# Turning rotated heads by fp32r products with an fp32r identity in a hybrid attention encoder

## The diff under test

The four transposes of a block become four ordinary matrix products of the same operands' fp32r values with an fp32r copy of the identity. ScalarE makes that copy once, behind the second token tile's rounding, and waits there for the identity's transfer; TensorE's wait for the identity now counts this copy too. The copy takes 512 bytes of each partition that were free.

```diff
         idn = place("idn", [P, P], F32, 0)
+        idn_r = place("idn_r", [P, P], F32R, 4.375)
...
                 for h in range(4):
-                    tr = pe.transpose(bank(4 + r % 2)[:, h * P:h * P + n], ktok[r % 2][0:n, h].rearrange("p a d -> p (a d)").bitcast(F32), idn[0:n, 0:n])
+                    tr = pe.matmul(bank(4 + r % 2)[:, h * P:h * P + n], ktok[r % 2][0:n, h].rearrange("p a d -> p (a d)"), idn_r[0:n, 0:n], start=True, stop=True)
                 tr.then_inc(s_tr, 1)
...
                 if i == 2:
-                    pe.wait_ge(s_idn, 16)
+                    pe.wait_ge(s_idn, 17)
                 if i >= 2 and KIND[i - 2] in ROTARY:
                     transpose_heads(i - 2)
...
                 for h in range(4):
-                    tr = pe.transpose(bank(6 + m % 2)[0:HB, h * P:h * P + n], qh[m % Q_BUFS][0:n, h].bitcast(F32), idn[0:n, 0:n])
+                    tr = pe.matmul(bank(6 + m % 2)[0:HB, h * P:h * P + n], qh[m % Q_BUFS][0:n, h], idn_r[0:n, 0:n], start=True, stop=True)
                 tr.then_inc(s_qbt, 1)
...
             first_x_split(1, s_xt0)
             w_hi_split(0, 2, NK)
             x_split(1)
+            act.wait_ge(s_idn, 16)
+            act.copy(idn_r[:], idn[:]).then_inc(s_idn, 1)
             row_squares(0)
             x_split(2)
```

## What the kernel has to compute

```python
hn = rmsnorm(x, g_attn)
qa, ka, va, c_q, c_kv, k_rope = split(hn @ w_in)
qa, ka = rope(qa), rope(ka)                       # (1024, 8, 64)
o_a = dilated_attention(qa, ka, va)               # windows (128,1), (512,4), (2048,16), merged
qb = rmsnorm(c_q, g_q_lora) @ w_uq                # (1024, 8, 64 + 32), rope on the last 32
kv = rmsnorm(c_kv, g_kv_lora) @ w_ukv             # keys 64, values 64 of each head
o_b = softmax([q_nope, rope(q_rot)] @ [k_nope, rope(k_rope)].T * 96 ** -0.5) @ v_b
x = x + concat(rmsnorm(o_a, g_out_a), rmsnorm(o_b, g_out_b)) @ w_o
u = depthwise_conv(rmsnorm(x, g_ffn) @ w_up, w_conv) + b_conv
x = x + (silu(u[:, :F]) * u[:, F:]) @ w_down      # F = 2816
y = rmsnorm(x, g_final)
```

## The kernel as it stood

| what | before |
|---|---|
| time, median of 3 runs (us) | 551.41 (551.24 to 565.9) |
| profiled execution, its time / span of its slowest core (us) | 550.53 / 548.7 |
| spans of the 8 cores (us) | 545.5 to 548.7 |
| granted clock of the cores | 0.987 to 0.997 |
| TensorE busy | 517.9 us, 94% |
| TensorE weight loads busy | 461.0 us, 84% |
| VectorE busy | 359.3 us, 65% |
| ScalarE busy | 290.2 us, 53% |
| GpSimd busy | 196.0 us, 36% |
| share of the chain that ended last: TensorE / VectorE / ScalarE / DMA | 76% / 9% / 8% / 2% |
| turns of `ktok` (line 691) | 88, median 272 ns, from 25.9 to 116.5 us |
| turns of `qh` (line 847) | 24, median 272 ns, from 230.2 to 237.1 us |

### Its profile

One profiled execution on the slowest core, in us unless ns is written; L12 is line 12 of the kernel. 1 busy time (PEld: TensorE's weight loads), 2 busy tenths in 40 slices (PEclk: granted clock), 3 DMA queues, 4 the chain that ended last, 5 costly groups with the idle time before them and its releaser, 6 DMA issues.

```text
span 548.7 us, 9366 instructions; the slowest of 8 cores (545.5 to 548.7 us)
## 1 busy us (share of the span) xinstructions
PE 517.9 (94%) x3762; PEld 461.0 (84%) x3762; DVE 359.3 (65%) x544; ACT 290.2 (53%) x536; POOL 196.0 (36%) x144
## 2 busy tenths in 40 slices
PE   3999899999999999999999999989999999999993
PEld 3898899999998666777677779989999999999992
DVE  3546663667665455598365179878778778778784
ACT  4677654481114554576344657564644645645554
POOL 0011320200203321000003325577677676676662
PEclk9999999999998999999999999999999999999997
DMA  8983504230202004301200286043544535546412
GB/s 226 312 248 117 147 0 145 87 93 1 78 1 99 1 2 87 72 0 47 108 0 1 78 274 226 12 182 124 222 176 171 231 136 210 190 156 229 154 40 76
DMA packets 15165, 65.29 MB, mean 119 GB/s; under 512 B 1800, under 2 KB 2568, under 8 KB 11410
## 3 DMA queue, kind: packets, MB, share of 16 engines
q1 hardware_dynamic: 15122, 64.69, 35.3%
HBM read 61.51 MB, written 1.05 MB: 114 GB/s over the span
## 4 chain that ended last, share of the span: by engine, by line
PE 76%; DVE 9%; ACT 8%; DMA 2%; issue 2%; SPq 1%; POOL 0%; ACTq 0%; DVEq 0%
PE pair L930 22%; PE pair L743 14%; PE pair L680 12%; PE pair L1000 11%; PE pair L778 5%; PE pair L901 4%; PE pair L697 4%; PE pair L788 3%; DMA sina<-in_sin_a 2%; ACT xtok L1040 1%; DVE pair L1427 1%; ACT w_hi L1026 1%; PE pair L711 1%; DVE on L1574 1%; PE pair L691 1%
## 5 line engine op out<-in xcount | busy, mean ns | idle before, releaser
L743 PE MATMUL pair<-w_hi,at_hi 128*128 128x256 f32 (+1 forms) x328 | 100.4, 306 | 10.5 <-DVE w_lo L1324 8.9
L743 PE MATMUL pair<-w_hi,at_lo 128*128 128x256 f32 (+1 forms) x328 | 97.6, 298 | 0.0
L743 PE MATMUL pair<-w_lo,at_hi 128*128 128x256 f32 (+1 forms) x328 | 97.6, 298 | 0.0
L930 PE MATMUL pair<-xn_hi,wu_hi 128*128 128x258 f32 x336 | 95.4, 284 | 2.2 <-DVE wu_lo L1522 1.5
L930 PE MATMUL pair<-xn_hi,wu_lo 128*128 128x258 f32 x336 | 95.3, 283 | 0.0
L930 PE MATMUL pair<-xn_lo,wu_hi 128*128 128x258 f32 x336 | 94.9, 282 | 0.0
L636 POOL TENSOR_TENSOR wu_lo<-wu_st,wu_hi 128x1024 fp32r<-128x1024 f32 x22 | 74.2, 3374 | 48.1 <-ACT wu_hi L1242 48.1
L743 PEld LDWEIGHTS pair<-w_hi,at_hi 128*128 128x128 f32 x328 | 62.8, 191 | 13.9 <-issue 8.5
L1526 DVE TENSOR_TENSOR wd_lo<-wd_st,wd_hi 128x1024 fp32r<-128x1024 f32 x22 | 68.6, 3117 | 2.4 <-ACT wd_hi L1246 1.8
L930 PEld LDWEIGHTS pair<-xn_hi,wu_hi 128*128 128x128 f32 x336 | 63.5, 189 | 3.9 <-DVE wu_lo L1522 1.7
L930 PEld LDWEIGHTS pair<-xn_lo,wu_hi 128*128 128x128 f32 x336 | 63.6, 189 | 0.7
(11 more groups left out here) (215 smaller groups left out, 1202.1 us busy)
## 6 DMA issues: line engine op xcount, KB each, us to landing
wu_st<-in_w_up SPq DMA_DIRECT2D x22, 1024.0 KB, 7.0
wd_st<-in_w_down SPq DMA_DIRECT2D x22, 512.0 KB, 4.8
w_st<-in_w_in SPq DMA_DIRECT2D x12, 512.0 KB, 6.0
xtok<-in_xr SPq DMA_DIRECT2D x8, 512.0 KB, 5.5
wo_st<-in_w_o SPq DMA_DIRECT2D x4, 1024.0 KB, 7.6
xst<-in_xt SPq DMA_DIRECT2D x7, 512.0 KB, 10.5
w_st<-in_w_in SPq DMA_DIRECT2D x4, 416.0 KB, 7.9
kb_hi<-krt_hi SPq DMA_DIRECT2D x2, 528.0 KB
```

The costliest lines, as they stand in the source:

```text
L743: mm = pe.matmul(dst, lhs, rhs, start=(k == 0 and m == 0), stop=(k == NK - 1 and m == 2))
L930: mm = pe.matmul(dst, lhs, rhs, start=(k == 0 and m == 0), stop=(k == NK - 1 and m == 2))
```

## Timing with the edit

The kernel needs nearly the same time, 0.24% more.

The changed kernel takes 551.86 us (median of 18 runs) beside 550.71 us for the kernel before (18 runs on the same chip). The ratio is 1.0024, 95% interval [1.0016, 1.0031]: about 1.3 us slower, small but measured. One execution of each kernel was slow (565.9 and 565.8 us; in the second, two cores had a granted clock of 0.93), and the ratio is taken without these two. It was forecast slower, by 9 us.

The account below looks back on a forecast made before the run. Rotary work was taken to bound until 61 us, then gapless TensorE to about 116 us and in mixer B's query block; 7.2 us, about 1 us and 0.8 us summed to +9 us, 560.0 us, range 549.5 to 562.5.

Parts of the forecast that it names:

- The 8.2 us that the forecast put on the turning of the heads: Input projection and mixer B: fp32r turns dearer than transposes, 7.2 us on 17 full blocks, about 1 us on seven earlier.
- The price of a narrow fp32r product: Blocks of four turns: 128-column fp32r products, shown by no row, take between about 0.27 and 0.86 us a block, now 0.44.
- the dear end: Blocks of four turns: each 128-column fp32r product priced like a float32 product, 0.21 us, 0.86 a block, adding 0.42 us.
- The cheap end: Blocks of four turns: one column a cycle, about 0.27 us; 13 blocks give back 2.2 us, less 0.8, kernel 550.0 us.
- The 7.2 us that this term put on 17 full blocks: 13 full blocks from 61 us on and 4 in mixer B: 0.42 us more each, 7.2 us.
- the 1 us for the seven earlier ones: Seven blocks before 61 us: some of the dearer turns is hidden, about 1 us remains.
- the bracket: Turns with 128 moving columns: two bounds, four at 0.86 us (float32 price) or about 0.27 us (one column a cycle).
- the prediction's last sentence on rivals, at 552 us: Turns of the heads: a turn held at its present pace by the weight load would give 552 us; no separate chance.
- The term for ScalarE's stop: ScalarE ahead of the table scaling: waits for the identity until 18.0 us; idle 1.31 us absorbs part, 0.8 us stays.
- What bounds the first stretch: Input projection up to 61 us: rotary work sets the pace; TensorE still waits 0.76 us for the rotated heads.

## Afterwards

### Why the prediction was wrong

The prediction gave 560 us, range 549.5 to 562.5, and said within 2%. The measured 551.86 us lies in the range, and the sign was right, but of the 9 us that it forecast about 1.3 came. What came is mainly ScalarE's stop for the identity: with nothing but the wait and the copy added to the kernel before, 1.1 us were lost. The 8.2 us that the forecast put on the turning of the heads, done in blocks of four turns, did not come; with the copy put where ScalarE idles, the turns cost 0.4 us.

**The price of a narrow fp32r product failed.** The prediction noted that all fp32r products of this kernel move 256 columns or more, put a turn of 128 columns between a float32 product (0.21 us each, 0.86 a block) and the pace of the wide fp32r products (0.27 a block), and judged the dear end likelier. No row bore that out. (The cheap end was also a little high: 256 columns in 0.12 us make 0.06 for 128 and 0.24 a block.) A block costs 0.45 us, beside 0.44 with the transposes. The 7.2 us that this term put on 17 full blocks do not exist, nor does the 1 us for the seven earlier ones: with the copy put later, the stretch from the scaling of the cosine table to the 8th block took 40.98 us, as before the change. The cheap end is not what happened either. In a kernel with four extra fp32r products ahead of each full block, those with 64 stationary and 128 moved columns took 0.07 us each, so the moved columns alone would allow it, but those with 128 stationary and only 64 moved columns took 0.11 us, as a whole turn does and as the two-row blocks do, which move two. What was missing from the bracket is the weight load as a pace of its own; it stood only in the prediction's last sentence on rivals, at 552 us. That the kernel came out there is in part luck: the load's pace equals that of the transposes only at 128 stationary columns (at mixer B's 96 it is 0.09 beside 0.11 us a turn), and the 552 were counted from 551.4 us, the median of three runs, where 18 give 550.71.

The load goes by its columns: 0.11 us for 128, 0.09 for the 96 of mixer B, and no more than 0.07 for 64. The Trainium skill, "TensorE: Matmul & The Clock Gate", section "LDWEIGHTS (loading the stationary operand)", has a load last its columns divided by 1.2, in ns, and says that rows do not matter. An estimate from it is 107, 80 and 53 ns for 128, 96 and 64 columns. The fp32r blocks agree, with 0.11 us for 128 columns both with 128 rows and with two, and 0.09 us for 96; for 64 the trace only gives the upper bound of 0.07 us. The float32 transposes of the same two rows do not: their loads start 0.06 us apart at 128 columns, and here the measurement decides.

**What the turns did cost.** In the input projection, 12 full blocks of about 0.02 us and one block of two rows with 0.20 us made the stretch from the 8th to the 21st block 0.44 us longer (51.82 to 52.26); a two-row transpose was cheap since it moves two columns only, and as an fp32r product it pays the full load. The prediction had no term for these blocks. A second one behind them cost nothing, since TensorE's wait ahead of the first attention scores shrank from 0.61 to 0.38 us. Mixer B gave back 0.14 us (6.52 to 6.38), the gain of its four full blocks less what its two-row blocks lose. With the turns as fp32r products and the copy moved to where ScalarE idles, the kernel took 0.4 us more than before, ratio 1.0008, interval [0.9999, 1.0017], which does not exclude no difference at all.

**The term for ScalarE's stop held, a little short, and it is the main cause.** The prediction had ScalarE stand for the identity until 18.0 us, lose part of that in the idle time ahead of the table scaling, and leave 0.8 us on the path. The copy started at 18.2 us as the median of the cores, the table scaling went from 19.69 to 20.76 us, 1.07 us later. Another 0.3 us, for which the prediction had no term, was lost because VectorE's low part of the third tile now ran just ahead of the first rotation, which started 1.27 us after the scaling, before 0.96, on every core. With the float32 transposes put back and only the wait and the copy kept, the kernel still took 1.1 us more than before, ratio 1.0020, interval [1.0009, 1.0030]. The profiled executions of a single core show the same parts. Core 2, whose granted clock is 0.997 in both, went from 545.5 to 547.6 us, and its stages account for the 2.1 us: the scaling starts 1.48 us later (the identity's landing differs between executions), 0.28 are added up to the 8th block, 0.44 up to the 21st, 0.14 come back in mixer B, and all other stretches differ by at most 0.1 us.

**What bounds the first stretch** was read rightly: up to 61 us the rotary work, not TensorE, sets the pace, so the delay of ScalarE arrived in full at the 8th block, where TensorE still waited 0.70 us for the rotated heads (0.76 before).

### What to carry to other kernels

In these runs a small matrix product cost the larger of two paces, that of its weight load and that of its moved columns, and the change of form lowered one and raised the other. Before pricing a product in a form that the trace lacks, look for its two ends in the rows that are there, such as blocks that move almost nothing. Here the trace of the kernel before already had the sign: a single 128-column weight load lasted 0.19 us in the wide fp32r products and 0.14 us in the transposes. And a one-off preparation costs what its engine waits for, not what it takes: a 0.3 us copy cost 1.1 us, within 0.5 to 1.7, because it waited for a transfer ahead of work on the path, and nothing that could be measured once it stood a few instructions later.

### What the runs showed of the hardware

Weight loads of float32 transposes start 0.06 us apart for 128 columns, those of fp32r products of the same data 0.11 us apart (single loads 0.14 and 0.19 us). For 96 columns it is 0.05 and 0.08 us. The transposes instead take 0.11 us to move 128 columns, with 96 stationary columns as with 128, where an fp32r product with 64 stationary columns needs 0.07 us. For a turn of 128 by 128 the two forms thus end at the same 0.11 us, the transpose held by its moved columns and the fp32r product by its weight load.
